# Who sums the conditioning vectors of layer 1: GpSimd in three places, or VectorE alone in the first feed-forward

## The chip, the cores and the metric

The kernel runs on the 8 cores of one Trainium2 chip. Each core has TensorE (matmuls into PSUM), VectorE, ScalarE and GpSimd for element-wise work, and SyncE, which only issues transfers. Every core computes one block of 128 rows of the output; nothing is exchanged between cores. The metric is the device time of the slowest core in microseconds (us).

## The reference, cut to what matters

A decoder of two layers on a sequence of 1024 rows of width 1024, in float32. Layer 0 mixes by latent attention with 8 heads, layer 1 by attention in a window of 128 with 16 heads; each is followed by a gated feed-forward of width 2816. Each sub-layer is scaled and shifted by vectors that come from a conditioning vector `c`:

```python
cond = silu(c)
for i in range(2):
    mod = cond @ ada_w[i] + ada_b[i]
    sh_m, sc_m, g_m, sh_f, sc_f, g_f = split(mod, 6)
    h = x * (1 + sc_m) + sh_m
    y = mixer_i(h)
    x = layer_norm(ALPHA * x + g_m * y, ln_mix_g[i], ln_mix_b[i])
    h = x * (1 + sc_f) + sh_f
    y = (silu(h @ w_gate) * (h @ w_up)) @ w_down
    x = layer_norm(ALPHA * x + g_f * y, ln_ffn_g[i], ln_ffn_b[i])
```

The twelve vectors of `mod` are numbered (layer, 0 to 5) in the order of the split. Each is a product of a row of 1024 numbers with a 1024 x 1024 matrix.

## The kernel before

**The modulation vectors.** A vector is not made by TensorE's contraction alone. Its matrix is read in eight slices of 128 x 1024 (`KC` is 8). A step multiplies one slice by a column of `cond`, one number to a partition, and adds it to an accumulator of 128 x 1024. After eight steps a matmul with `ones` adds the partitions and lays the vector out on all of them: the *fold* (L615 to L623), in two halves. `fold_out` (L1446) turns the result into a gate, or into a scale (two instructions to a half) or shift of rows. The two vectors of the first mixer, (0, 0) and (0, 1), are made by VectorE at the start. Of the rest, `POOL_VECS` belong to GpSimd (eight, numbered P0 to P7) and `DVE_VECS` to VectorE (two, D0 and D1). GpSimd's step (`ada_step`, L1728) is a multiply (L1739), an add (L1742) and the load of the slice after the next into the same one of two buffers. VectorE's step (`add_ada1`, L1513) is one instruction that multiplies and adds (L1520); its slices are loaded by SyncE between weight tiles.

**Weights in two parts.** Every product is made from float32 operands split in a rounded part and a rest (`hi` and `lo`), three matmuls in place of one (`three`, L389). A weight tile of 128 x 2048 lands in `w_raw`, ScalarE rounds it to `w_hi` (L915), and VectorE subtracts to get `w_lo` (L1239, "the split"). Four tiles are split by GpSimd (`POOL_SPLIT`). There are three slots for `w_hi` and `w_lo`, so a tile is rounded only when TensorE is done with the one before it in its slot.

**Orders.** Each engine runs one list of instructions in program order, and the lists meet in semaphores. Nothing is scheduled at run time, so the order in the text of each engine's function is the order of its work, and an instruction that waits holds back all behind it.

**The first feed-forward** handles two token tiles (`t` 0 and 1) and 11 weight blocks `b`; unit `u` is 2b + t, and two units make a pair. For TensorE (L691 to L708) a unit is half 0 of gate and up, the transposes of the unit before (`ff_transposes`), half 1, then the down-projection of the unit before. VectorE's list (L1523 to L1556) is, for unit `u`: `ft_lo` of the unit before (L1526), for which `down` waits; in an odd unit the split of the next block's first gate-up tile; `ff` (L1544); a split, in an even unit that of this block's down tile, in an odd one that of the next block's second gate-up tile; then a fold, if `FOLD_AFTER` names the unit. VectorE's two steps of a pair are both in the odd unit, each behind a split. The second feed-forward has one token tile and no modulation work.

**GpSimd's list** has its first nine steps, then in the attention two steps per head, each behind a multiplication of `prob` (L1766), then the rows and the residual input `xo` (L1788 to L1795), steps until the first layer norm's rows and residuals (`scale_rows`, `residual`), steps through the first feed-forward, and the eight steps of P7, cut up around the splits, the residual and the window attention of layer 1. The fold of P6 is in the window attention, that of P7 behind its output projection.

## Time and profile before

| what | value |
|---|---|
| three runs | 795.32, 800.72, 805.99 us, median 800.72 |
| profiled execution | slowest core (core 2) 806.9 us from first to last instruction, the other cores 772.5 to 796.3; no time is listed for it beside this span |
| mean granted clock of TensorE | 0.878 on core 2, 0.911 to 0.948 on cores 4 to 7 |
| busy on core 2 | TensorE 686 us, VectorE 531, GpSimd 477, ScalarE 317 |
| chain that ended last | TensorE 51%, VectorE 29%, transfers 8%, waits for nothing visible 5% |
| transfers | 152.15 MB, 189 GB/s over the span |

Stages on core 2: attention with 8 heads from 135 to 294 us, output projection and first norm to 345, first feed-forward to 571, norm and layer 1's projections to 620, window attention and output projection to 690, norm and second feed-forward to 797.

A row of the timeline has the start in us, the duration in us, engine, source line, operation, output<-inputs with their shapes, a count, and in brackets how long the engine was idle before it and what ended that. A row of a window has the stretch, its length, then for each engine the busy us and in brackets the number of instructions (TensorE's matmuls, its weight loads, VectorE, ScalarE, GpSimd; or one engine alone, where it is asked for), the granted clock as a share of full speed, the DMA engines' busy share and GB/s. A row by source line has minimum/median/maximum duration in ns; a row of groups ends in busy us, mean ns, and idle time before. A matmul's duration is modelled and longer than its distance to the next, so its starts are what counts.

### The profile page before, as it was taken

Reading aid. Unit: us, or ns where it says so; the run is one execution under the profiler, and the core shown is the slowest. Engines: PE = TensorE matmul, PEld = TensorE weight load, DVE = VectorE, ACT = ScalarE, POOL = GpSimd, SP = SyncE. Lnnn points to the kernel's source line nnn. Section 1 sums busy time; section 2 is a strip of 40 time slices with the busy share of each in tenths; the row PEclk is TensorE's granted clock in tenths of the full one; section 3 lists DMA queues with packets and bytes.
Section 4 is the critical chain, followed back from the end, with each engine's and each line's share of the span. In section 5 each row is a group of like instructions: output and inputs, shape, how many; then the busy total and the mean of one; then the engine's idle time right before and its main releaser. Section 6 shows DMA issues by size and latency. Waiting matters only on the chain.

```text
span 806.9 us, 8061 instructions; the slowest of 8 cores (772.5 to 806.9 us)
## 1 busy us (share of the span) xinstructions
PE 686.3 (85%) x3038; PEld 540.1 (67%) x3038; DVE 531.1 (66%) x536; ACT 317.4 (39%) x422; POOL 476.5 (59%) x338
## 2 busy tenths in 40 slices
PE   0378787999999998698888989899897898889994
PEld 0378785678787885476666667777666665668873
DVE  4657664353535354976777777665898447898986
...
GB/s 265 344 205 161 149 166 96 27 130 53 99 60 104 53 114 201 130 242 286 185 255 288 288 240 285 277 210 227 164 182 157 79 0 105 308 348 344 346 347 26
DMA packets 29644, 152.15 MB, mean 189 GB/s; under 512 B 3827, under 2 KB 3875, under 8 KB 18598
## 3 DMA queue, kind: packets, MB, share of 16 engines
...
q8 instruction: 24, 0.39, 0.2%
...
## 4 chain that ended last, share of the span: by engine, by line
PE 51%; DVE 29%; DMA 8%; issue 5%; ACT 4%; POOL 1%; SPq 1%; DVEq 0%; ACTq 0%
PE ps L390 14%; PE ps L392 12%; PE ps L391 12%; DVE w_lo L1239 12%; DVE ada_acc L1520 4%; DVE ht L1499 3%; DMA xg<-in_xt 3%; DMA w_raw<-in_w_gu 2%; DMA xa<-in_xo 2%; PE ps L571 2%; ACT w_hi L915 2%; PE ps L552 2%; DVE ht L1497 2%; PE ps L557 2%; DMA ada<-in_ada_w 2%
## 5 line engine op out<-in xcount | busy, mean ns | idle before, releaser
L1239 DVE TENSOR_TENSOR w_lo<-w_raw,w_hi 128x2048 fp32r<-128x2048 f32 (+2 forms) x85 | 218.6, 2576 | 64.8 <-ACT w_hi L915 64.3
L915 ACT ACTIVATE w_hi<-w_raw 128x2048 fp32r<-128x2048 f32 (+2 forms) x89 | 166.4, 1874 | 89.8 <-PE ps L392 80.7
L1742 POOL TENSOR_TENSOR acc<-acc,ada_raw 128x1024 f32<-128x1024 f32 x64 | 179.7, 2808 | 23.3 <-DMA acc<-in_ada_b 18.6
L390 PE MATMUL ps<-w_hi,ht_hi 128*128 128x512 f32 x296 | 127.6, 431 | 21.8 <-DVE w_lo L1239 15.7
L392 PE MATMUL ps<-w_hi,ht_lo 128*128 128x512 f32 x296 | 122.4, 414 | 0.0
L391 PE MATMUL ps<-w_lo,ht_hi 128*128 128x512 f32 x296 | 122.1, 413 | 0.0
L1739 POOL TENSOR_SCALAR ada_raw<-ada_raw,cond 128x1024 f32<-128x1024 f32 x64 | 93.5, 1460 | 22.4 <-DMA ada_raw<-in_ada_w 20.7
L390 PEld LDWEIGHTS ps<-w_hi,ht_hi 128*128 128x128 f32 x296 | 59.8, 202 | 42.8 <-DVE w_lo L1239 18.2
L392 PEld LDWEIGHTS ps<-w_hi,ht_lo 128*128 128x128 f32 x296 | 59.7, 202 | 13.4
L391 PEld LDWEIGHTS ps<-w_lo,ht_hi 128*128 128x128 f32 x296 | 60.2, 203 | 11.7 <-issue 0.3
L390 PE MATMUL ps<-w_hi,ft_hi 128*128 128x512 f32 x132 | 54.3, 411 | 9.3 <-DVE ft_lo L1526 9.3
L1766 POOL TENSOR_SCALAR prob<-prob,row_inv 128x1024 f32<-128x1024 f32 (+1 forms) x16 | 17.0, 1061 | 69.2 <-DVE row_inv L1399 69.2
L392 PE MATMUL ps<-w_hi,ft_lo 128*128 128x512 f32 x132 | 52.7, 399 | 0.0
L391 PE MATMUL ps<-w_lo,ft_hi 128*128 128x512 f32 x132 | 52.6, 399 | 0.0
L1726 POOL DMA_DIRECT2D ada_raw<-in_ada_w x64 | 38.4, 600 | 18.4 <-POOL acc L1742 18.4
L1392 DVE TENSOR_REDUCE row_max<-ps 128x1 f32<-128x1024 f32 (+1 forms) x16 | 18.5, 1158 | 45.9 <-PE ps L557 45.9
L1044 ACT ACTIVATE prob<-ps,neg_max 128x1024 f32<-128x1024 f32 (+1 forms) x16 | 17.0, 1061 | 71.6 <-DVE neg_max L1393 71.6
L1520 DVE SCALAR_TENSOR_TENSOR ada_acc<-ada_raw,cond,ada_acc 128x1024 f32<-128x1024 f32 x16 | 43.4, 2712 | 0.0
L390 PEld LDWEIGHTS ps<-w_hi,ft_hi 128*128 128x128 f32 x132 | 25.6, 194 | 20.0 <-issue 11.7
L1108 ACT ACTIVATE ft_hi<-ps 128x256 fp32r<-128x256 f32 x33 | 12.4, 375 | 65.8 <-PE ps L674 65.8
L1721 POOL TENSOR_TENSOR w_lo<-w_raw,w_hi 128x2048 fp32r<-128x2048 f32 x4 | 18.9, 4716 | 29.6 <-ACT w_hi L915 29.5
L1127 ACT ACTIVATE silu<-ps 128x256 f32<-128x256 f32 x33 | 12.7, 384 | 57.2 <-PE ps L392 57.1
...
## 6 DMA issues: line engine op xcount, KB each, us to landing
...
ada_raw<-in_ada_w POOLq DMA_DIRECT2D x64, 512.0 KB, 4.2
...
ada<-in_ada_w SPq DMA_DIRECT2D x16, 512.0 KB, 10.6
...
ada_raw<-in_ada_w SPq DMA_DIRECT2D x16, 512.0 KB, 5.2
...
```

Source lines behind the costliest of these rows:

```text
L390: pe.matmul(out, stat[0], mov[0], start=first, stop=False, skip_group_check=True)
L391: pe.matmul(out, stat[0], mov[1], start=False, stop=False, skip_group_check=True)
L392: return pe.matmul(out, stat[1], mov[0], start=False, stop=last, skip_group_check=True)
L915: act.activation(w_hi[:, SLOT[n], 0:width], land[LAND[n]][:, 0:width], ACT.Copy).then_inc(w_rounded, 1)
L1239: dve.tensor_tensor(w_lo[:, SLOT[n], 0:width], land[LAND[n]][:, 0:width], w_hi[:, SLOT[n], 0:width].bitcast(F32), ALU.subtract).then_inc(w ...
L1392: own(dve.tensor_reduce(row_max[:, col:col + 1], banks(2 * t)[:, t * P:SEQ], AX, ALU.max))
L1499: dve.scalar_tensor_tensor(ht[t][:, half(k)], ht[t][:, half(k)], rstd[:, t:t + 1], shift[:, half(k)], ALU.mult, ALU.add).then_inc(h_ok[t] ...
L1520: dve.scalar_tensor_tensor(ada1_acc[:, v, :], ada1_raw[:, k % 2, :], cond[:, kc:kc + 1], ada1_acc[:, v, :], ALU.mult, ALU.add).then_inc(ad ...
L1721: pool.tensor_tensor(w_lo[:, SLOT[n], 0:W[n][2]], land[LAND[n]][:, 0:W[n][2]], w_hi[:, SLOT[n], 0:W[n][2]].bitcast(F32), ALU.subtract).the ...
L1726: pool.dma_start(ada_raw[:, s % 2, :], A["ada_w"][layer, which, s % KC]).then_inc(ada_in[s % 2], 16)
L1739: own(pool.tensor_scalar(raw, raw, cond[:, kc:kc + 1], 1.0, ALU.mult, ALU.mult))
L1742: ins = pool.tensor_tensor(total, total, raw, ALU.add)
```

## The change

VectorE takes all six vectors of layer 1, GpSimd keeps the four of layer 0. VectorE's steps are all in the first feed-forward, 48 in place of 16: `ADA_STEPS` gives three to unit 1, then three to each even and two to each odd unit up to 19. They come behind the unit's last split, ahead of its fold. Their slices go to four buffers, the two of GpSimd and the two of VectorE, and are loaded by GpSimd's queue, each when the buffer's step is done (`load_late`). SyncE's queue has weights only, and waits for the 48th step ahead of the bias row of layer 1. GpSimd takes three steps per head in the attention instead of two, the last of which stands between the `prob` multiplications of two heads, and so is done with its 32 steps when the attention ends. In the first feed-forward it clears accumulators, loads, and does its residuals; in layer 1 it has no steps left. The folds come after units 1, 4, 8, 11, 14 and 17; the one in the window attention goes, that behind the output projection stays.

```diff
-POOL_VECS = [(0, 2), (0, 4), (0, 3), (0, 5), (1, 0), (1, 2), (1, 3), (1, 5)]
-DVE_VECS = [(1, 1), (1, 4)]
-ACCS = 4
-FOLDS = [("P", 0), ("P", 1), ("P", 2), ("P", 3), ("D", 0), ("P", 4), ("P", 5), ("D", 1), ("P", 6), ("P", 7)]
+POOL_VECS = [(0, 2), (0, 4), (0, 3), (0, 5)]
+DVE_VECS = [(1, 1), (1, 0), (1, 2), (1, 4), (1, 3), (1, 5)]
+FOLDS = [("P", v) for v in range(4)] + [("D", v) for v in range(6)]
 FI = {f: n for n, f in enumerate(FOLDS)}
-FOLD_AFTER = {5: ("P", 3), 11: ("D", 0), 13: ("P", 4), 17: ("P", 5), 19: ("D", 1)}
+FOLD_AFTER = {1: ("P", 3), 4: ("D", 0), 8: ("D", 1), 11: ("D", 2), 14: ("D", 3), 17: ("D", 4)}
+ADA_STEPS = [0, 3] + [3, 2] * 9 + [0, 0]
...
+        late_raw = [t[:, k, :] for t in (ada_raw, ada1_raw) for k in range(2)]
+        late_acc = [ada1_acc[:, k, :] for k in range(2)] + [t[:] for t in acc]
...
-            first = WT["w_dn", 0, 1]
-            between = {first + 3 * (k // 2) + k % 2: k for k in range(2 * KC)}
             for n in range(4, len(W)):
                 load_w(n)
-                if n in between:
-                    k = between[n]
-                    v, kc = divmod(k, KC)
-                    layer, which = DVE_VECS[v]
-                    if kc == 0:
-                        sp.wait_ge(acc1_zero, v + 1)
-                        sp.dma_start(ada1_acc[0:1, v, :], A["ada_b"][layer, which]).then_inc(ab1_in, 16)
-                    if k >= 2:
-                        sp.wait_ge(ada1_used, k - 1)
-                    sp.dma_start(ada1_raw[:, k % 2, :], A["ada_w"][layer, which, kc]).then_inc(ada1_in[k % 2], 16)
-                if n == first + 3 * KC:
-                    sp.wait_ge(ada1_used, 2 * KC)
+                if n == WT["w_qkv", 0]:
+                    sp.wait_ge(ada1_used, 6 * KC)
...
-                    src = acc[f[1] % ACCS][:, half(i)]
+                    src = acc[f[1]][:, half(i)]
                 else:
                     pe.wait_ge(ada1_used, KC * (f[1] + 1))
-                    src = ada1_acc[:, f[1], half(i)]
+                    src = late_acc[f[1]][:, half(i)]
...
-                    for i in range(2):
-                        fold_half(FOLDS[8], i, ps[:, 6 + i, :])
...
-                else:
-                    pe.wait_ge(fold_free, 7 + j)
...
-                return fold_free, 2 * (FI[f] if FI[f] < 3 else FI[f] - 5) + 2
-            gate_of = [("P", 0), ("P", 3), ("P", 5), ("P", 7)]
-            rows_of = [[("P", 1), ("P", 2)], [("D", 0), ("P", 4)], [("D", 1), ("P", 6)], []]
+                return fold_free, 2 * min(FI[f], 3) + 2
+            gate_of = [("P", 0), ("P", 3), ("D", 2), ("D", 5)]
+            rows_of = [[("P", 1), ("P", 2)], [("D", 0), ("D", 1)], [("D", 3), ("D", 4)], []]
...
-                        dve.wait_ge(ab1_in, 16 * (v + 1))
-                    dve.wait_ge(ada1_in[k % 2], 16 * (k // 2 + 1))
-                    dve.wait_ge(ada1_used, k)
-                    dve.scalar_tensor_tensor(ada1_acc[:, v, :], ada1_raw[:, k % 2, :], cond[:, kc:kc + 1],
-                                             ada1_acc[:, v, :], ALU.mult, ALU.add).then_inc(ada1_used, 1)
+                        dve.wait_ge(ab1_in, 16 * (6 if v == 5 else 5))
+                    slot, before = k % 4, 2 * KC if k % 4 < 2 else 0
+                    dve.wait_ge((ada_in + ada1_in)[slot], 16 * (before + k // 4 + 1))
+                    if k:
+                        dve.wait_ge(ada1_used, k)
+                    dve.scalar_tensor_tensor(late_acc[v], late_raw[slot], cond[:, kc:kc + 1], late_acc[v],
+                                             ALU.mult, ALU.add).then_inc(ada1_used, 1)
...
-                        if 2 < u < 2 * KC + 2:
-                            add_ada1(u - 3)
...
-                        if t and 2 <= u < 2 * KC + 2:
-                            add_ada1(u - 2)
+                        for k in range(sum(ADA_STEPS[:u]), sum(ADA_STEPS[:u + 1])):
+                            add_ada1(k)
...
-            fold_out(FOLDS[8], 0, ps[:, 6, :], fold_free)
             window_inverses(1)
-            fold_out(FOLDS[8], 1, ps[:, 7, :], fold_free)
...
-                raw, total = ada_raw[:, s % 2, :], acc[q % ACCS][:]
+                raw, total = ada_raw[:, s % 2, :], acc[q][:]
                 if kc == 0:
-                    if q >= ACCS:
-                        pool.wait_ge(fold_mm, 2 * FI["P", q - ACCS] + 2)
                     pool.memset(total, 0.0).then_inc(acc_zero, 1)
                     pool.wait_ge(acc_zero, q + 1)
-                    pool.dma_start(acc[q % ACCS][0:1, :], A["ada_b"][layer, which]).then_inc(ab_in, 16)
+                    pool.dma_start(acc[q][0:1, :], A["ada_b"][layer, which]).then_inc(ab_in, 16)
...
-                    ada_step(early + 2 * h + t)
+                    ada_step(early + 3 * h + t)
+                if h < HEADS - 1:
+                    ada_step(early + 3 * h + 2)
...
+            def load_late(k):
+                layer, which = DVE_VECS[k // KC]
+                if k >= 4:
+                    pool.wait_ge(ada1_used, k - 3)
+                pool.dma_start(late_raw[k % 4], A["ada_w"][layer, which, k % KC]).then_inc((ada_in + ada1_in)[k % 4], 16)
+            def load_late_b(v):
+                layer, which = DVE_VECS[v]
+                pool.dma_start(late_acc[v][0:1, :], A["ada_b"][layer, which]).then_inc(ab1_in, 16)
+            pool.wait_ge(fold_mm, 2 * 3)
+            for v in range(2, 5):
+                pool.memset(late_acc[v], 0.0).then_inc(acc1_zero, 1)
             pool.wait_ge(y_mm[1], 2)
             for v in range(2):
-                pool.memset(ada1_acc[:, v, :], 0.0).then_inc(acc1_zero, 1)
-            for s in range(early + 2 * HEADS, 4 * KC):
-                ada_step(s)
+                pool.memset(late_acc[v], 0.0).then_inc(acc1_zero, 1)
+            pool.wait_ge(acc1_zero, 5)
+            for v in range(5):
+                load_late_b(v)
+            for k in range(4):
+                load_late(k)
...
-            for s in range(4 * KC, steps - KC):
-                ada_step(s)
+            for k in range(4, 4 * KC):
+                load_late(k)
+            pool.wait_ge(fold_mm, 2 * FI["P", 3] + 2)
+            pool.memset(late_acc[5], 0.0).then_inc(acc1_zero, 1)
+            pool.wait_ge(acc1_zero, 6)
+            load_late_b(5)
+            for k in range(4 * KC, 6 * KC):
+                load_late(k)
             pool.wait_ge(fold_mm, 2 * FI["D", 1] + 2)
             pool.dma_start(bo_row[:], A["b_o"]).then_inc(bo_in, 16)
-            late = steps - KC
-            for s in range(late, late + 2):
-                ada_step(s)
             split(POOL_SPLIT[2])
...
             residual(0, 1)
-            for s in range(late + 2, late + 5):
-                ada_step(s)
             for j in range(WKV):
...
                 pool.tensor_tensor(sprob[:, j % 2], sprob[:, j % 2], inv, ALU.mult).then_inc(sp_ok, 1)
-            for s in range(late + 5, steps):
-                ada_step(s)
```

## Rows read from the trace of the kernel before

**Rows 1.** Windows of the whole span, three stages

```profile
345.00:571.00 226.00, 202.94 (x820) 155.77 (x820) 158.57 (x105) 75.78 (x76) 183.70 (x108) 0.94 0.77 252
...
620.00:690.00 70.00, 63.84 (x235) 44.41 (x233) 38.40 (x65) 28.84 (x69) 35.22 (x22) 0.73 0.26 87
...
690.00:797.00 107.00, 99.82 (x455) 80.22 (x454) 90.76 (x67) 74.13 (x62) 14.14 (x6) 1.00 0.88 307
```

**Rows 2.** By source line, then groups by form: VectorE's adds

```profile
L1520 DVE SCALAR_TENSOR_TENSOR ada_acc<-ada_raw,cond,ada_acc x16: 1272/2758/3440, 371.3 to 531.0; 128x1024 f32<-128x1024 f32 x16
...
L1261 DVE SCALAR_TENSOR_TENSOR acc<-ada,cond,acc 128x1024 f32<-128x1024 f32 x14 | 19.2, 1372 | 5.9 <-DMA ada<-in_ada_w 5.0
```

**Rows 3.** Timeline of TensorE in the first feed-forward: start us, us, what

```profile
448.95 0.39 PE L390 MATMUL ps<-w_hi,ht_hi 128*128 128x512 f32 x1
...
454.73 0.47 PE L390 MATMUL ps<-w_hi,ft_hi 128*128 128x512 f32 x1
...
457.57 1.88 PE L623 MATMUL ps<-ada_acc,ones 128*128 128x512 f32 x4
...
467.83 0.47 PE L390 MATMUL ps<-w_hi,ft_hi 128*128 128x512 f32 x1 [1.33 <-DVE ft_lo L1526]
...
470.64 0.39 PE L390 MATMUL ps<-w_hi,ht_hi 128*128 128x512 f32 x1
...
473.50 0.48 PE L390 MATMUL ps<-w_hi,ht_hi 128*128 128x512 f32 x1
```

**Rows 4.** Timeline of ScalarE, then VectorE, for the same pair

```profile
449.21 1.92 ACT L915 ACTIVATE w_hi<-w_raw 128x2048 fp32r<-128x2048 f32 x1 [3.40 <-PE ps L392]
...
451.16 2.29 DVE L1239 TENSOR_TENSOR w_lo<-w_raw,w_hi 128x2048 fp32r<-128x2048 f32 x1 [4.85 <-ACT w_hi L915]
```

**Rows 5.** Timeline of VectorE: first stage, then first feed-forward

```profile
13.33 4.09 DVE L1261 SCALAR_TENSOR_TENSOR acc<-ada,cond,acc 128x1024 f32<-128x1024 f32 x3 [1.47 <-DMA ada<-in_ada_w]
...
368.72 0.42 DVE L1526 TENSOR_TENSOR ft_lo<-ps,ft_hi 128x256 fp32r<-128x256 f32 x1 [0.70 <-ACT ft_hi L1108]
...
465.34 0.69 DVE L1458 SCALAR_TENSOR_TENSOR row_s<-ps,ln_g 128x512 f32<-128x512 f32 x1
...
565.26 0.42 DVE L1526 TENSOR_TENSOR ft_lo<-ps,ft_hi 128x256 fp32r<-128x256 f32 x1 [1.14 <-ACT ft_hi L1108]
```

**Rows 6.** Late first feed-forward: a window, then the timeline of TensorE

```profile
520.00:530.00 10.00, 10.00 (x36) 7.36 (x35) 9.12 (x6) 3.18 (x4) 9.11 (x6) 0.81 0.43 159
...
521.95 0.43 PE L390 MATMUL ps<-w_hi,ft_hi 128*128 128x512 f32 x1
```

**Rows 7.** DMA issues: KB each, median us to landing

```profile
ada_raw<-in_ada_w POOLq DMA_DIRECT2D x64, 512.0 KB, 4.2
```

**Rows 8.** Timeline of GpSimd, then TensorE, around the attention

```profile
162.19 1.12 POOL L1766 TENSOR_SCALAR prob<-prob,row_inv 128x1024 f32<-128x1024 f32 x1 [1.52 <-DVE row_inv L1399]
...
167.14 0.60 POOL L1726 DMA_DIRECT2D ada_raw<-in_ada_w  x1 [0.30 <-POOL acc L1742]
...
179.42 1.12 POOL L1766 TENSOR_SCALAR prob<-prob,row_inv 128x1024 f32<-128x1024 f32 x1 [3.11 <-DVE row_inv L1399]
...
316.38 2.18 POOL L1795 TENSOR_SCALAR xa<-xa 128x1024 f32<-128x1024 f32 x2 [14.97 <-DMA xa<-in_xo]
...
169.65 1.25 PE L571 MATMUL ps<-ident,prob 128*128 128x128 f32 x8
```

**Rows 9.** Window for `ht`, timeline of VectorE, chain of waits, after first feed-forward

```profile
576.30:585.00 8.70, 8.39 (x4) 0.69 0.19 62
...
576.37 0.75 DVE L1497 SCALAR_TENSOR_TENSOR ht<-res,mean_var,row_s 128x512 f32<-128x512 f32 x1
...
630.60 2.74 DVE L1607 TENSOR_TENSOR sk_rest<-sk,sk_split 128x256 fp32r<-128x256 f32 x2
...
644.91 3.71 PE ps L623 x4
...
682.03 4.35 DVE L1239 TENSOR_TENSOR w_lo<-w_raw,w_hi 128x2048 fp32r<-128x2048 f32 x1 [1.19 <-ACT w_hi L915]
```

## Prediction

> **What bounds the kernel now.** I began with the span by stage and engine [rows 1]. TensorE looks busy everywhere, but its busy time is modelled, so I asked how long the same work takes where nothing holds it. In the second feed-forward GpSimd is nearly idle and TensorE runs at granted clock 1.00. In the first, 184 us of GpSimd work lie beside 159 us of VectorE work: GpSimd multiplies and adds the modulation vectors. A VectorE add of 1024 columns has a median of 2.76 us there, against a mean of 1.37 in the kernel's first stage [rows 2]. Then I took single units (one weight block, one token tile) apart on TensorE [rows 3], and on ScalarE and VectorE [rows 4]. A unit without stalls is 470.64 - 467.83 = 2.81 us of down-projection, 473.50 - 470.64 = 2.86 for the first gate-up half with the transposes, and 2.85 for the second (the same twelve matmuls): 8.52 us. A pair (both token tiles) is 17.0 us, while nine pairs, from the even tile's `ft_lo` at 368.72 to that at 565.26, take 196.5 us, 21.8 each [rows 5]. So the first feed-forward waits for VectorE, 4 to 5 us a pair.
>
> **VectorE's adds in the first feed-forward.** There are 16 before and 48 after; GpSimd's arithmetic there goes. An add must be priced without GpSimd beside it: three in a row took 4.09 us [rows 5], 1.36 each, the wait for the one before included. I take that, as it is the same instruction on the same shapes; the bounds are 1.27, the shortest in this stage, and 2.76, today's median [rows 2]. The count looks like a gain: three splits at 2.29, four small operations at 0.4 and five adds at 1.36 are 15.3 us a pair, under TensorE's 17.0.
>
> But the order matters. In an even unit VectorE does `ff`, the split of the down weights, then three adds, and only then `ft_lo`, for which TensorE's next down-projection waits. The split can't be early: its slot is free when the odd unit begins (448.95 [rows 3]), ScalarE rounds at 449.21 and VectorE splits from 451.16 to 453.45 [rows 4]. Before, the down-projection starts at 454.73, without a wait for `ft_lo` [rows 3]. With three adds (4.1 us) `ft_lo` runs from 457.6 to 458.0 and the down-projection starts at 458.1, 9.15 us after the odd unit began. TensorE then needs down, two gate-up halves and down again, 2.81 + 2.86 + 2.85 + 2.81 = 11.3 us, until the next odd unit begins and the ring closes: a pair is 9.15 + 11.3 = 20.5 us. VectorE's other half fits: from 458.0 two splits, `ff` and two adds are 2.2 + 0.4 + 2.2 + 2.7 = 7.5 us, so the odd `ft_lo` is done by 466, and TensorE wants it at 466.6. So the ring gives most of the freed time back: nine pairs are 184.5 us.
>
> **Folds.** A scale fold is four operations of 0.69 (2.6 us, starts overlapping), a shift or gate fold two (1.3) [rows 5]. After an even unit VectorE has them behind the adds, in the ring; after an odd one TensorE's matmuls cost 1.8 (1.88 less overlap [rows 3]). Within the nine pairs: 2.6 (D0, unit 4) + 1.3 (D1, 8) + 1.8 (D2, 11) + 2.6 (D3, 14) + 1.8 (D4, 17) = 10.1. Together 194.6. From about 520 on this core the granted clock was 0.81, and a matmul that took 0.39 us takes 0.43 [rows 3, 6]. 11.3 us of TensorE in the ring become 12.5 by the durations and 13.9 by the clock, 1.2 to 2.6 us more for each of the last three pairs; I take 1.6, near the durations: 199.5 against 196.5, **+3 us**. Ends: -6 (adds at 1.27, clock 1.00) and +38 (adds at 2.76: 1.4 x 3 x 9). The first pair gets three adds and a gate fold that it had not, against the contention that it loses; I take nothing, between -2 and +3.
>
> **Transfers.** A pair moves three weight tiles and five half-size tiles, about what it moves now, at a DMA share of 0.77 where the second feed-forward holds 0.88 [rows 1]. GpSimd's loads land in 4.2 us in the median [rows 7]. In the ring a buffer is freed at about 7 us and needed at 24.9, 17 us later; the tightest is the second add of the odd unit, with 8.5, and it has 0.6 us to spare. No wait, at the worst 1 us a pair. SyncE's queue loses its waits for adds among the weight loads, but waits for the 48th add ahead of `b_row`; behind it stand the `w_qkv` tiles. That add is in unit 19 and the next slot is free only then: nothing. GpSimd's `b_o` load stands behind the late loads, well before its use: nothing.
>
> The Trainium skill (SBUF — State Buffer, section Who interferes with whom) says that a VectorE instruction with two SBUF inputs contends with a GpSimd instruction that reads SBUF, and that the later one blocks fully. By that rule the adds should be free once GpSimd only issues loads; the trace agrees with 2.76 against 1.37. The page's warning that VectorE can starve the writing of descriptors for GpSimd's own DMAs speaks against the change; 4.2 us to landing, beside this much VectorE work, doesn't show it.
>
> **GpSimd in the attention.** It has three steps per head instead of two. A step is a multiply, an add and a load, 4.4 us (from 163.31, when head 1's `prob` is done, to 167.74). GpSimd idles 1.5 us ahead of that `prob`, so it comes 2.9 us late; three further heads have 3.1 us of idle time, as head 2 at 179.42, and come 1.3 us late, 7 us in all. But TensorE takes head 1's `prob` at 169.65, 6.3 us after it was done [rows 8]. The lateness hides there: **0**, and +7 if the cover were gone. After the attention no `ada_raw` load stands ahead of `xo`, for which GpSimd waits 15 us with all others behind it [rows 8]: **-1** (0 to -3).
>
> **Behind the first feed-forward.** GpSimd's last eight steps go. Four `ht` operations of the norm took 8.39 us where one alone takes 0.75: 5.4 us. `sk_rest` took 2.74 for two, of 256 columns each, where 0.8 is free: 2.0. The fold of a shift in the window part, 3.71. The split at 682.03, 4.35 where 2.29 is free: 2.1 [rows 4, 9]. TensorE waits for the first, second and fourth, and does the third: **-13.2**. GpSimd's own splits there stay and still block. Ends: -8 (the race between such a split and the norm turns against us) and -18 (TensorE, idle for less time, keeps a higher clock).
>
> **Sum.** +3 - 1 - 13 = -11 on the span of 806.9: 796, or 0.986 of it. The three runs have a median of 800.72, below the profiled span; 0.986 x 800.72 = **790 us**. Less than 2% (16 us) can't be told from no change here.
>
> **Rivals.**
> 1. The adds find gaps, and TensorE sets the pair. For: VectorE's sum is under 17.0. Against: the adds stand ahead of `ft_lo`. Nine pairs at 17.0 and two thirds of the folds are 160, 39 us under my 199.5: 751; if the ring is half as tight as drawn, 770. Chance 0.13 for 750 to 778.
> 2. The clock: 0.73 in the window part on this core, 1.00 later [rows 1]. At 0.85 its 63.8 us of TensorE would be 9 us shorter: 781. The other way as likely: 799. Chance 0.17, halved.
> 3. GpSimd bounds the attention, and TensorE waits for `prob`: +7, 797. Chance 0.10.
> 4. Slower: the adds aren't freed, because GpSimd goes on issuing a load for each. At today's 2.76 us an add the ring is 4.2 us longer: +38, 828; halfway, 809. It turns the forecast to a loss from 1.8 us an add. Against: nothing of GpSimd's reads SBUF there once its residuals are done. Chance 0.10.
>
> My forecast, 781 to 800, has 0.50.
>
> **Range and chances.** 770 to 808 takes in rivals 2 and 3 and parts of 1 and 4. Faster by over 2% (under 784.7): rival 1, half of 2 and a little of the forecast, 0.31. Slower (over 816.7): half of rival 4 and something for what I don't see, 0.08. Within: 0.61.
>
> **What the profile after would show.** Adds of 1.3 to 1.4 us; pairs of 20.5 us with TensorE waiting for `ft_lo` at the even unit's down-projection, more after the folds of units 4 and 14; `prob` late, and no wait of TensorE for it; `ht` at 0.75 us behind. It would be wrong if pairs were near 17 or above 22, or the time behind shrank by under 8 us.

## The result and the profile after

The changed kernel has a median of 800.75 us (797.52 to 804.12, 20 runs), the one before 799.24 (20 runs beside them): a ratio of 1.0054, with a 95% interval from 1.0036 to 1.0072. The forecast was 790 us, 0.986. The change costs about 4 us where 11 were to be gained. In some executions one die's cores show a lower granted clock than the other's; the ratios leave these out, while the medians are over all runs.

One profile of each kernel isn't enough here: the granted clock differs from core to core and from run to run. Each kernel was therefore profiled a second time, the two on different chips, and the stages are compared by the median over the eight cores. The stages are cut at VectorE's first and last row maximum of the attention, at the `ft_lo` operations of the feed-forwards, and at the first row maximum of the window part.

| stage, us | before | before, again | after | after, again |
|---|---|---|---|---|
| attention | 139.6 | 139.5 | 126.7 | 138.2 |
| from it to the first `ft_lo` | 65.2 | 65.3 | 62.5 | 62.9 |
| first feed-forward, first pair | 18.4 | 17.9 | 29.6 | 29.7 |
| the next nine pairs | 194.1 | 194.0 | 198.7 | 200.7 |
| last unit | 4.4 | 4.7 | 4.2 | 4.2 |
| to the window part | 62.7 | 64.2 | 57.7 | 57.8 |
| to the second feed-forward | 69.1 | 68.9 | 66.3 | 66.2 |
| second feed-forward | 81.5 | 81.6 | 90.4 | 81.6 |

Six rows repeat between the two profiles of a kernel. By their means the change costs 11.5 us in the first pair and 5.7 in the next nine, and gains 2.6 ahead of the first feed-forward, 0.4 in its last unit, 5.7 and 2.8 behind it: +5.7 us in all. The runs give 0.0054 x 799.24 = 4.3. Attention and second feed-forward don't repeat; the clock sets them, and the section on the forecast comes back to it.

**Windows.** The same stretches of core 2 as in [rows 1], in the profile after (us; busy and count of TensorE, its weight loads, VectorE, ScalarE, GpSimd; granted clock, DMA share, GB/s):

```profile
345.00:571.00 226.00, 194.01 (x755) 151.45 (x754) 149.40 (x132) 68.36 (x68) 29.18 (x50) 0.89 0.68 237
...
620.00:690.00 70.00, 62.58 (x279) 45.30 (x278) 42.11 (x70) 38.58 (x77) 18.56 (x11) 0.90 0.41 133
...
690.00:797.00 107.00, 96.97 (x386) 79.10 (x384) 84.32 (x63) 62.34 (x52) 4.37 (x2) 0.84 0.72 247
```

GpSimd's 184 us in the first feed-forward have become 29, VectorE has 149 instead of 159, and TensorE gets 755 matmuls into the stretch instead of 820. Both element-wise engines do less, and the stage is longer.

**The adds**, by source line and form (ns, shortest, median and longest), answering to [rows 2]:

```profile
L1510 DVE SCALAR_TENSOR_TENSOR acc<-ada_raw,cond,acc x32: 1277/1284/1287, 416.2 to 556.2; 128x1024 f32<-128x1024 f32 x32
...
L1510 DVE SCALAR_TENSOR_TENSOR ada_acc<-ada_raw,cond,ada_acc x16: 1277/1284/3219, 340.2 to 409.9; 128x1024 f32<-128x1024 f32 x16
```

Their median falls from 2758 to 1284 ns. The longest is not much shorter than before: 3219 ns, in the first group, which begins at 340.2.

**An even unit**, from the timeline of VectorE and then TensorE on core 2, answering to [rows 3, 4]:

```profile
404.93 2.29 DVE L1227 TENSOR_TENSOR w_lo<-w_raw,w_hi 128x2048 fp32r<-128x2048 f32 x1 [4.32 <-ACT w_hi L903]
...
407.14 4.06 DVE L1510 SCALAR_TENSOR_TENSOR ada_acc<-ada_raw,cond,ada_acc 128x1024 f32<-128x1024 f32 x3
...
411.12 0.42 DVE L1516 TENSOR_TENSOR ft_lo<-ps,ft_hi 128x256 fp32r<-128x256 f32 x1
...
411.68 0.47 PE L382 MATMUL ps<-w_hi,ft_hi 128*128 128x512 f32 x1 [2.45 <-DVE ft_lo L1516]
```

Split, three adds, `ft_lo`, down-projection, one behind the other. TensorE stands for 2.45 us at the head of the down-projection. Before, in the pair of [rows 3], it did not wait there; between 340 and 600 us of core 2 its waits for `ft_lo` added up to 6.4 us, and now to 33.0.

**The first pair** (VectorE, then GpSimd, then TensorE):

```profile
334.60 0.42 DVE L1516 TENSOR_TENSOR ft_lo<-ps,ft_hi 128x256 fp32r<-128x256 f32 x1 [1.29 <-ACT ft_hi L1096]
...
340.20 8.75 DVE L1510 SCALAR_TENSOR_TENSOR ada_acc<-ada_raw,cond,ada_acc 128x1024 f32<-128x1024 f32 x3
...
350.07 0.41 DVE L1516 TENSOR_TENSOR ft_lo<-ps,ft_hi 128x256 fp32r<-128x256 f32 x1
...
358.13 2.29 DVE L1227 TENSOR_TENSOR w_lo<-w_raw,w_hi 128x2048 fp32r<-128x2048 f32 x1 [7.33 <-ACT w_hi L903]
...
364.32 0.42 DVE L1516 TENSOR_TENSOR ft_lo<-ps,ft_hi 128x256 fp32r<-128x256 f32 x1
...
337.97 3.30 POOL L1769 TENSOR_SCALAR xa<-res,rstd,neg_mean 128x1024 f32<-128x1024 f32 x1
...
341.36 3.23 POOL L1770 TENSOR_TENSOR xa<-xa,ln_g 128x1024 f32<-128x1024 f32 x1
...
344.66 3.20 POOL L1771 TENSOR_TENSOR xa<-xa,ln_b 128x1024 f32<-128x1024 f32 x1
...
350.62 0.77 PE L382 MATMUL ps<-w_hi,ft_hi 128*128 128x512 f32 x1 [4.71 <-DVE ft_lo L1516]
```

The three adds of unit 1 take 8.75 us instead of 4.06. Beside them lie GpSimd's three large operations of the second residual (`xa`), which read SBUF. `ft_lo` of unit 1 comes at 350.07, and TensorE's down-projection has waited 4.71 us for it. Then its first matmul takes 0.77 us; the windows show why (first the one ahead of the wait, then the one behind it; the third column from the right is the granted clock):

```profile
335.00:345.00 10.00, 10.00 (x42) 7.43 (x41) 9.90 (x6) 2.58 (x3) 9.73 (x5) 0.97 0.84 281
...
350.00:358.00 8.00, 7.38 (x21) 5.92 (x22) 0.81 (x3) 1.82 (x1) 1.11 (x3) 0.62 0.79 276
```

The clock had been 0.97 and is 0.62 after the wait, so part of that stretch ran at the lower level, 1.2 GHz. The next split waits 7.33 us for ScalarE's `w_hi`, and ScalarE waits for these matmuls.

**Behind the first feed-forward** the four `ht` operations of tile 0's norm are at 0.75 us each, as forecast [rows 9]. Not so those of tile 1 (core 3, VectorE, GpSimd, TensorE):

```profile
583.83 3.46 DVE L1485 SCALAR_TENSOR_TENSOR ht<-res,mean_var,row_s 128x512 f32<-128x512 f32 x1
...
590.23 4.87 DVE L1487 SCALAR_TENSOR_TENSOR ht<-ht,rstd,row_b 128x512 f32<-128x512 f32 x1
...
581.72 5.02 POOL L1707 TENSOR_TENSOR w_lo<-w_raw,w_hi 128x2048 fp32r<-128x2048 f32 x1 [42.15 <-ACT w_hi L903]
...
589.73 4.81 POOL L1707 TENSOR_TENSOR w_lo<-w_raw,w_hi 128x2048 fp32r<-128x2048 f32 x1
...
595.15 1.11 PE L631 MATMUL ps<-ident,ht 128*128 128x128 f32 x4 [4.89 <-DVE ht L1487]
```

Two of them take 3.46 and 4.87 us beside GpSimd's two splits of weights, and TensorE waits 4.89 us for them. That isn't new. The same two operations in the first profile before (core 2):

```profile
596.30 4.52 DVE L1497 SCALAR_TENSOR_TENSOR ht<-res,mean_var,row_s 128x512 f32<-128x512 f32 x1
...
603.75 4.87 DVE L1499 SCALAR_TENSOR_TENSOR ht<-ht,rstd,row_b 128x512 f32<-128x512 f32 x1
```

Over both profiles of a kernel the four operations take 11 to 13 us on 9 of 16 cores before and on 13 of 16 after, and 3.0 to 3.3 us on the others.

### The profile page after: what moved, and what is told of

It reads as the page before. It is cut to its first block, busy times and chain, and to the rows that moved or that the text cites. A ratio compares the mean times of both kernels' runs of the same rounds, so it can differ in the third digit from the quotient of the medians.

```text
span 800.2 us, 8057 instructions; the slowest of 8 cores (785.9 to 800.2 us)
## 1 busy us (share of the span) xinstructions
PE 671.2 (84%) x3038; PEld 534.1 (67%) x3038; DVE 522.4 (65%) x568; ACT 314.6 (39%) x422; POOL 332.0 (41%) x292
## 4 chain that ended last, share of the span: by engine, by line
PE 56%; DVE 18%; DMA 7%; issue 6%; ACT 5%; POOL 5%; SPq 1%; DVEq 0%; ACTq 0%; POOLq 0%
PE ps L382 16%; PE ps L383 15%; PE ps L384 15%; DVE w_lo L1227 4%; ACT w_hi L903 3%; DMA xg<-in_xt 3%; DVE acc L1510 2%; POOL acc L1726 2%; DVE ht L1487 2%; DMA xa<-in_xo 2%; DVE ada_acc L1510 2%; DMA ada<-in_ada_w 2%; PE ps L563 1%; PE ps L395 1%; PE ps L544 1%
## 5 line engine op out<-in xcount | busy, mean ns | idle before, releaser
L1227 DVE TENSOR_TENSOR w_lo<-w_raw,w_hi 128x2048 fp32r<-128x2048 f32 (+2 forms) x85 | 200.3, 2361 | 74.3 <-ACT w_hi L903 74.1
L1789 POOL DMA_DIRECT2D ada_raw<-in_ada_w x48 | 25.3, 529 | 173.3 <-DVE acc L1510 119.3
L382 PE MATMUL ps<-w_hi,ft_hi 128*128 128x512 f32 x132 | 61.2, 464 | 35.9 <-DVE ft_lo L1516 35.9
L1726 POOL TENSOR_TENSOR acc<-acc,ada_raw 128x1024 f32<-128x1024 f32 x32 | 83.0, 2594 | 4.9 <-DMA acc<-in_ada_b 2.5
L382 PEld LDWEIGHTS ps<-w_hi,ht_hi 128*128 128x128 f32 x296 | 60.3, 204 | 24.4 <-DVE w_lo L1227 3.9
L384 PEld LDWEIGHTS ps<-w_hi,ht_lo 128*128 128x128 f32 x296 | 59.7, 202 | 13.2
L382 PEld LDWEIGHTS ps<-w_hi,ft_hi 128*128 128x128 f32 x132 | 29.8, 226 | 47.4 <-issue 39.1
L383 PE MATMUL ps<-w_lo,ft_hi 128*128 128x512 f32 x132 | 59.9, 454 | 0.0
L384 PE MATMUL ps<-w_hi,ft_lo 128*128 128x512 f32 x132 | 59.8, 453 | 0.0
L1510 DVE SCALAR_TENSOR_TENSOR acc<-ada_raw,cond,acc 128x1024 f32<-128x1024 f32 x32 | 41.0, 1283 | 2.1
L1723 POOL TENSOR_SCALAR ada_raw<-ada_raw,cond 128x1024 f32<-128x1024 f32 x32 | 37.1, 1160 | 2.9 <-DMA ada_raw<-in_ada_w 2.2
L382 PE MATMUL ps<-w_hi,h_hi 128*128 128x320 f32 (+1 forms) x80 | 28.0, 349 | 9.5 <-DVE h_lo L1262 6.8
L384 PEld LDWEIGHTS ps<-w_hi,ft_lo 128*128 128x128 f32 x132 | 30.0, 228 | 7.1
```

What stands on the lines that cost most here:

```text
L382: pe.matmul(out, stat[0], mov[0], start=first, stop=False, skip_group_check=True)
L383: pe.matmul(out, stat[0], mov[1], start=False, stop=False, skip_group_check=True)
L384: return pe.matmul(out, stat[1], mov[0], start=False, stop=last, skip_group_check=True)
L1227: dve.tensor_tensor(w_lo[:, SLOT[n], 0:width], land[LAND[n]][:, 0:width], w_hi[:, SLOT[n], 0:width].bitcast(F32), ALU.subtract).then_inc(w ...
L1510: dve.scalar_tensor_tensor(late_acc[v], late_raw[slot], cond[:, kc:kc + 1], late_acc[v], ALU.mult, ALU.add).then_inc(ada1_used, 1)
L1723: own(pool.tensor_scalar(raw, raw, cond[:, kc:kc + 1], 1.0, ALU.mult, ALU.mult))
```

## The experiments

In each, unless it says otherwise, the edit is to the changed kernel. Medians of stages are over the eight cores of the profiled run.

### Both kernels profiled again

> The unchanged kernel before, profiled once more, since its first profile (span 806.9) lies above the median of its runs. Theory (six cores of the attention at granted clock 0.82 and about 140 us are typical, and the first profile is only a little slow elsewhere): attention again 139 to 141 us on most cores, second feed-forward 80 to 82 us at clock 1.00, span near 800, the 7 us of difference in the window part. Rival (the first profile was unusual in its attention): attention near 125 us on most cores; then the gain of the changed kernel there is not a gain.

808.72 us, beside runs of 800.13 to 812.67 on the same chip; medians in the table. Attention: 137.8 to 141.3 us on all eight cores. The first profile's attention was typical on six cores, and its two at 125 us were not. The window part didn't account for the difference in span: that stage took 68.9 us here too.

> The unchanged changed kernel, profiled once more. Theory now held after before_3steps and adds_before_split (a core's attention takes 125 to 127 us at granted clock 1.00 and 138 to 141 us at about 0.81, in either kernel; the clock of a core there is not set by the change): some cores of this profile may show about 140 us, as they did with the adds moved. Rival (GpSimd's pace keeps the clock at 1.00 in this kernel): 126.7 us on all eight again. First feed-forward 231 to 238 us, first pair near 29.5, in either case.

814.83 us, beside 798.41 to 825.37 of before on this chip. Attention: 137.8 to 140.0 us. The rival falls: GpSimd's pace doesn't keep the clock at 1.00. First pair 28.2 to 29.8, as in the first profile.

### The third step per head alone

In the kernel before:

```diff
-                    ada_step(early + 2 * h + t)
+                    ada_step(early + 3 * h + t)
+                if h < HEADS - 1:
+                    ada_step(early + 3 * h + 2)
...
-            for s in range(early + 2 * HEADS, 4 * KC):
+            for s in range(early + 3 * HEADS - 1, 4 * KC):
```

> The kernel before with GpSimd's third step per head in the attention alone (steps 25 to 31 move from the first feed-forward into the attention; nothing else changes). Theory (GpSimd then bounds the attention, and TensorE, slowed, keeps granted clock 1.00): attention 126 to 127 us on all eight cores at clock 1.00, 12 to 14 us less than before; the first feed-forward a few us shorter, since 7 steps of GpSimd are gone from it; the second feed-forward loses clock as it did in the changed kernel if that loss hangs on the attention. Whole: 10 to 20 us less if the clock isn't lost later, within 5 us if it is. Rival (the gain in the attention came from the rest of the change, or was a state of the profiled run): attention 139 to 141 us, whole within 3 us.

Ratio 0.9888 (0.9761 to 1.0014), so no difference is shown in the total. Attention 139.6 us in the median, 137.7 to 141.2 over the cores: my theory of that moment was wrong, and the rival right. But the stage behind it fell from 65.2 to 62.9, so nearly all that the changed kernel gains there (62.5 and 62.9) comes from this part alone. The nine pairs, 195.8, were not shorter for seven steps less in them.

### The adds ahead of the split

```diff
+                        if t == 0:
+                            for k in steps:
+                                add_ada1(k)
                         if u < 2 * NF - 1:
                             split(WT["w_dn", 0, b] + 2 * t)
-                        for k in range(sum(ADA_STEPS[:u]), sum(ADA_STEPS[:u + 1])):
-                            add_ada1(k)
+                        if t:
+                            for k in steps:
+                                add_ada1(k)
```

(`steps` is the same range.)

> The changed kernel with one move: in an even unit VectorE's three adds stand ahead of the split of the down weights, in the 4 us in which it waits for ScalarE's w_hi, instead of behind it. Theory (the ring through split, three adds, ft_lo and the down-projection sets the pair): nine pairs fall from 204 us to 164 to 170 at clock 1.00, and the whole by 30 to 40 us. If the denser TensorE work brings the clock to 0.81 in the stage, nine pairs come to 185 to 195 and the whole falls by 8 to 20 us. Rival (VectorE's adds, or the loads behind them, bound the pair by their count and not by their place): nine pairs stay at 198 or above and the time within 5 us.

795.21 us (777.87 to 811.58) beside 805.66 (800.13 to 812.67) of before; the runs spread too far for a ratio. By the stage it is plain: nine pairs have a median of 172.2 us, against 198.7 and 200.7, so 26.5 and 28.5 less for a reordering. Three clean pairs of core 2 are 17.0 us each. Its timeline of VectorE:

```profile
405.09 0.42 DVE L1532 TENSOR_TENSOR ff<-silu,ps 128x256 f32<-128x256 f32 x1 [1.59 <-ACT silu L1115]
...
405.43 4.06 DVE L1510 SCALAR_TENSOR_TENSOR ada_acc<-ada_raw,cond,ada_acc 128x1024 f32<-128x1024 f32 x3
...
409.41 2.29 DVE L1227 TENSOR_TENSOR w_lo<-w_raw,w_hi 128x2048 fp32r<-128x2048 f32 x1
...
412.40 0.42 DVE L1516 TENSOR_TENSOR ft_lo<-ps,ft_hi 128x256 fp32r<-128x256 f32 x1 [0.69 <-ACT ft_hi L1096]
```

`ff`, three adds, the split, and then VectorE is idle for 0.69 us until ScalarE has `ft_hi`. Nothing stands between the split and `ft_lo` any more. The same 48 adds, with the same loads, so neither their number nor the transfers set the pair of the changed kernel: their place does. The 164 to 170 us of the theory were for clock 1.00; the five cores at 0.98 or 0.99 in the stage have 167.2 to 172.4, the two at 0.87 have 178.1 and 179.1. What is over isn't taken apart, but VectorE now does wait for loads, on core 2 for 13.7 us in seven waits, where it had no such wait in the changed kernel. The first pair is still 27.1 us.

### The adds without their length

```diff
-                    dve.scalar_tensor_tensor(late_acc[v], late_raw[slot], cond[:, kc:kc + 1], late_acc[v],
+                    dve.scalar_tensor_tensor(late_acc[v][:, 0:8], late_raw[slot][:, 0:8], cond[:, kc:kc + 1], late_acc[v][:, 0:8],
```

> The changed kernel with each of VectorE's 48 adds in the first feed-forward cut to 8 of its 1024 columns, so the sums of these vectors are left out but for those columns; every wait, load and fold stays. Theory (the length of the adds is what sets the pair, by the ring): nine pairs from 204 us to 160 to 168 at clock 1.00, as TensorE's 17.0 plus folds; first pair 18 to 24. The whole 30 to 45 us less, 15 to 25 if the granted clock falls in the stage. Rival (the waits for the loads, or the folds' waits, set the pair): nine pairs stay above 190.

Ratio 0.9567 (0.9459 to 0.9675). The sums of these vectors are left out but for 8 columns. Nine pairs 175.3 us: what the ring cost is in the adds' length, and taking it away altogether gives little more than moving the adds did. Here the medians (175.3 and 172.2) mix clocks, four cores at 0.86 or 0.87 here and two there. At 0.98 or more the nine pairs are 164.9 to 172.0 us here and 167.2 to 172.4 there, at 0.87 or below 178.7 to 179.6 and 178.1 to 179.1. So the 160 to 168 for clock 1.00 was a little low. The first pair is 23.6 us, still 5 more than before. VectorE's row for the adds of unit 1 (core 0):

```profile
354.01 6.01 DVE L1510 SCALAR_TENSOR_TENSOR ada_acc<-ada_raw,cond,ada_acc 128x8 f32<-128x8 f32 x3
...
370.53 0.88 DVE L1510 SCALAR_TENSOR_TENSOR ada_acc<-ada_raw,cond,ada_acc 128x8 f32<-128x8 f32 x3
```

Three operations on 8 columns take 6.01 us; three more in unit 2, with GpSimd's residuals done, take 0.88. So the time of unit 1's adds in this kernel is waiting for GpSimd, not adding.

### First adds in unit 2

```diff
-ADA_STEPS = [0, 3] + [3, 2] * 9 + [0, 0]
+ADA_STEPS = [0, 0] + [3, 2] * 9 + [3, 0]
```

> The changed kernel with one move: the three adds of unit 1 go to unit 20, so that the first adds come with unit 2, when GpSimd has done more of its residuals. Theory (the first pair is 11 us longer since its three adds block on GpSimd's reads and delay ft_lo): first pair from 29.7 to 20 to 24 us, the last pair 2 to 4 us longer as it takes three adds, whole 3 to 8 us less. Rival (the first pair waits for weights or for the norm of the second tile, whatever the adds do): first pair stays at 28 or more, whole within 2 us or slower.

847.24 us (845.12 to 854.33) beside 805.66 of before: 5% slower, which neither theory nor rival had. The first pair did fall, to 22.0 us on all cores, but the nine others rose to 225.3. TensorE's waits in the stage on core 2 (us in total, times, longest), first in the changed kernel:

```profile
PE ps L382 <- DVE ft_lo L1516: 33.0, 11, 4.7
```

and in this one:

```profile
PE ps L382 <- DVE ft_lo L1516: 21.7, 7, 3.1
...
PE ps L615 <- DVE ada_acc L1510: 14.1, 2, 8.4
...
PE ps L615 <- DVE acc L1510: 11.7, 3, 7.1
```

The two last lines are new. L615 is the fold's matmul. With every sum one unit later or two, five of them end in the very unit behind which TensorE folds them, and TensorE's queue stands in front of sums that VectorE adds last in that unit. Waits of 25.8 us on this core, and pairs of 25.1 to 32.0 us that hold a fold, where clean ones take 20.2.

### The same with the folds one unit later

```diff
-FOLD_AFTER = {1: ("P", 3), 4: ("D", 0), 8: ("D", 1), 11: ("D", 2), 14: ("D", 3), 17: ("D", 4)}
+FOLD_AFTER = {1: ("P", 3), 5: ("D", 0), 9: ("D", 1), 12: ("D", 2), 15: ("D", 3), 18: ("D", 4)}
```

> Adds from unit 2 as before, and the folds of the five VectorE vectors one unit later each (units 5, 9, 12, 15 and 18), so that TensorE's fold matmuls find their sums ready. Theory (the 50 us by which adds_from_unit2 was slower were TensorE's waits for sums that ended in the fold's own unit: 25.8 us in them directly, and pairs of 27 to 32 us after each): pairs back to 21 to 24.5 us, first pair near 22 as there, against 29.7 in the changed kernel; first feed-forward 222 to 230 us, whole 3 to 9 us less than the changed kernel. Rival (the later start itself costs: the pairs with three adds in the even unit fall otherwise): pairs stay above 24.5, whole slower than the changed kernel.

Nine pairs 200.8, first pair 22.0, the whole feed-forward 228.5 in the sum of the medians against 232.5 and 234.6. So the loss of the run above was the folds' waits, shown by undoing them alone. The total, 810.26 us (799.54 to 816.25) beside 811.71 (798.41 to 825.37) of before, doesn't resolve a few us.

### The residuals without their length

GpSimd's arithmetic between the first norm and the late loads, cut to 8 columns (`c`), so that what the next norm adds to its input is left out but for these; the two row scalings and the first operation of each residual are cut in the same way:

```diff
-                own(pool.tensor_tensor(xa[t][:], xa[t][:], ln_g[s % 2][:], ALU.mult))
-                pool.tensor_tensor(xa[t][:], xa[t][:], ln_b[s % 2][:], ALU.add).then_inc(xa_ok[t], 1)
+                c = slice(0, 8 if s == 0 else D)
...
+                own(pool.tensor_tensor(xa[t][:, c], xa[t][:, c], ln_g[s % 2][:, c], ALU.mult))
+                pool.tensor_tensor(xa[t][:, c], xa[t][:, c], ln_b[s % 2][:, c], ALU.add).then_inc(xa_ok[t], 1)
```

> The changed kernel with GpSimd's arithmetic behind the first norm (two row scalings and six operations of the two residuals) cut to 8 of 1024 columns; the residual that the next norm adds is left out but for those. VectorE's three adds of unit 1 stay where they are. Theory (of the first pair's 11.4 us, contention is the larger part: the three adds took 8.75 us where 4.06 is free, and other VectorE work there is held too): the three adds take 4.1 us, first pair 23 to 25.5 instead of 29.7. Rival (the adds' own place ahead of ft_lo is all of it; the blocks were hidden): first pair 28 to 30. Nine pairs 199 to 201 in either case, whole 4 to 6 us less by the theory, nothing by the rival.

First pair 22.1 us on all eight cores, 7.6 less than with the residuals. This goes past the theory's 23 to 25.5. The timeline of VectorE:

```profile
330.05 0.42 DVE L1516 TENSOR_TENSOR ft_lo<-ps,ft_hi 128x256 fp32r<-128x256 f32 x1 [1.53 <-ACT ft_hi L1096]
...
335.17 4.05 DVE L1510 SCALAR_TENSOR_TENSOR ada_acc<-ada_raw,cond,ada_acc 128x1024 f32<-128x1024 f32 x3
...
340.35 0.41 DVE L1516 TENSOR_TENSOR ft_lo<-ps,ft_hi 128x256 fp32r<-128x256 f32 x1
...
352.10 0.42 DVE L1516 TENSOR_TENSOR ft_lo<-ps,ft_hi 128x256 fp32r<-128x256 f32 x1
```

The three adds take 4.05 us. `ft_lo` of unit 1 comes 10.3 us after that of unit 0, where it took 15.5. The next one follows after 11.75, where it took 14.25, though nothing of GpSimd's arithmetic lay in that stretch in the changed kernel. Here is the window behind the down-projection that there began after the 4.71 us wait:

```profile
340.00:346.00 6.00, 6.00 (x28) 4.80 (x27) 1.27 (x4) 2.30 (x2) 0.05 (x1) 1.00 0.94 350
```

Clock 1.00 instead of 0.62. ScalarE's next `w_hi` starts 3.07 us after that down-projection does, and started 5.56 us after it in the changed kernel: these are the 2.5 us. So contention costs 5.2 us directly and 2.5 more by the clock that falls behind the wait. The nine pairs are unchanged at 201.1. The total, 810.54 us (807.20 to 815.65) beside 809.97 (802.91 to 814.39) of before, can't show 7 us.

### GpSimd's last eight steps without their length

In the kernel before:

```diff
-                own(pool.tensor_scalar(raw, raw, cond[:, kc:kc + 1], 1.0, ALU.mult, ALU.mult))
+                c = slice(0, 8 if s >= steps - KC else D)
+                own(pool.tensor_scalar(raw[:, c], raw[:, c], cond[:, kc:kc + 1], 1.0, ALU.mult, ALU.mult))
...
-                ins = pool.tensor_tensor(total, total, raw, ALU.add)
+                ins = pool.tensor_tensor(total[:, c], total[:, c], raw[:, c], ALU.add)
```

> The kernel before with the arithmetic of GpSimd's last eight steps cut to 8 of 1024 columns (their loads, waits and the fold stay; that vector's sum is left out but for those columns). Theory (these steps are what the changed kernel gains behind the first feed-forward): from the last ft_lo to the first window maximum 63.5 us falls to 58, the stage after it from 69 to 66: 8 to 9 us. The fold of a shift in the window part, worth 3.7 in the prediction, stays here, so if it were worth that, the gain here would be 4 us smaller than in the changed kernel. Rival (the gain there came from elsewhere, for instance from loads that are gone): under 3 us.

Ratio 0.9853 (0.9723 to 0.9983). The two stages take 56.1 and 65.3 us: 7.4 less than the mean of the two profiles before in the one, and 3.7 in the other, 11.1 together. The changed kernel gets 8.5. The fold of a shift in the window part stays here, and no loss of 3.7 us shows for it: its stage is 65.3 us, and the changed kernel's, without it, 66.3. On core 2 the race of tile 1's norm with the splits ends well (VectorE, then GpSimd):

```profile
590.57 1.06 DVE L1497 SCALAR_TENSOR_TENSOR ht<-res,mean_var,row_s 128x512 f32<-128x512 f32 x1
...
583.82 4.67 POOL L1721 TENSOR_TENSOR w_lo<-w_raw,w_hi 128x2048 fp32r<-128x2048 f32 x1 [2.34 <-ACT w_hi L915]
...
594.57 5.90 POOL L1721 TENSOR_TENSOR w_lo<-w_raw,w_hi 128x2048 fp32r<-128x2048 f32 x1 [3.48 <-ACT w_hi L915]
```

GpSimd's two splits come at 583.82 and 594.57, and between them the norm's operation at 590.57 takes 1.06 us; VectorE is through with the norm at 593.9. In the changed kernel (core 3, above) the two splits lie at 581.72 and 589.73, on top of it. The edit doesn't decide this: the race ends well on four of the eight cores here, where the stage up to the window part takes 54.4 or 54.5 us, and badly on the four others, where it takes 57.6 to 59.3. Why the splits are at times nearer together isn't settled.

### All moves together

```diff
-ADA_STEPS = [0, 3] + [3, 2] * 9 + [0, 0]
+ADA_STEPS = [0, 0] + [3, 2] * 9 + [3, 0]
...
-FOLD_AFTER = {1: ("P", 3), 4: ("D", 0), 8: ("D", 1), 11: ("D", 2), 14: ("D", 3), 17: ("D", 4)}
+FOLD_AFTER = {1: ("P", 3), 5: ("D", 0), 9: ("D", 1), 13: ("D", 2), 15: ("D", 3), 19: ("D", 4)}
```

and the adds of even units ahead of the split, as above.

> All three moves together: the even unit's adds ahead of its split, first adds in unit 2, folds behind odd units only (1, 5, 9, 13, 15, 19). Theory: first pair 20 to 22 us, clean pairs 17.0, a fold's pair 18.8, at granted clock 1.00: first feed-forward 185 to 190 us, whole 765 to 775. Where the clock falls to 0.81 in the stage (pairs of 19.4), 778 to 785. Rival (without stalls the granted clock falls everywhere and gives the gain back): first feed-forward 205 or more on most cores, whole above 790.

768.07 us, ratio 0.953 (0.9467 to 0.9593) to before, and so faster than both kernels, since the changed one is within 1% of before. First pair 18.8, nine pairs 172.0, the feed-forward 195 in the sum of the medians. I had put it at 185 to 190. One thing that holds it up (timeline of VectorE, core 6):

```profile
378.88 1.29 DVE L1510 SCALAR_TENSOR_TENSOR ada_acc<-ada_raw,cond,ada_acc 128x1024 f32<-128x1024 f32 x1 [4.05 <-DMA ada_raw<-in_ada_w]
```

The third add of unit 4, the eighth in all, waits 4.05 us for its load. There are four buffers, and this one is free when the fourth add, the first of unit 3, is done. GpSimd issued the load at once, at 368.81, and it took 10 us to land, in a stretch in which the DMA engines were 94% busy. GpSimd's residuals had been over since 354.7 and didn't hold it. With two adds in unit 2 instead of three the eighth add comes a unit later, while its load still follows the fourth:

```diff
-ADA_STEPS = [0, 0] + [3, 2] * 9 + [3, 0]
+ADA_STEPS = [0, 0, 2, 2] + [3, 2] * 8 + [3, 1]
...
-FOLD_AFTER = {1: ("P", 3), 5: ("D", 0), 9: ("D", 1), 13: ("D", 2), 15: ("D", 3), 19: ("D", 4)}
+FOLD_AFTER = {1: ("P", 3), 7: ("D", 0), 9: ("D", 1), 13: ("D", 2), 15: ("D", 3), 19: ("D", 4)}
```

> As best1, but units 2 and 3 take two adds each, all even units from 4 on three, unit 21 the last one, and the folds stand behind units 1, 7, 9, 13, 15 and 19. Theory (the 4 us wait of the third add of unit 4 for its load, and the splits pressed behind it, cost best1 the 3 to 4 us by which its second and third pairs exceed 17.0 and 18.8): nine pairs from 172 to 167 to 170, whole 2 to 5 us less than best1. Rival (they cost nothing, since the clock or the folds set these pairs): nine pairs 171 to 173, whole within 2 us of best1.

Ratio 0.9419 (0.9331 to 0.9508); nine pairs 167.7 in the median. The stage agrees with the theory's 167 to 170 (two cores at clock 0.86 have 180.4 and 181.2, the other six 165.0 to 172.9); the two totals were measured on different chips and their intervals overlap, so which is the faster isn't shown. TensorE's wait for `ft_lo` in the stage on core 2, which had been 33.0 us in eleven waits:

```profile
PE ps L382 <- DVE ft_lo L1516: 3.5, 3, 1.4
```

## Why the prediction was wrong

**The ring: right, and 3 us short.** The prediction drew split, three adds, `ft_lo`, down-projection, and put nine pairs at 199.5 us. They are 198.7 and 200.7 in the medians. On core 2, where the forecast's start of 196.5 was read, they are 204. What was short is the difference: before's median is 194 and not core 2's 196.5, so the ring costs 5.7 us and not 3. What a pair without a fold takes hangs on the clock. Two such pairs of core 0, second profile after:

```profile
400.69:422.48 21.79, 18.70 (x76) 14.92 (x76) 14.45 (x14) 7.05 (x7) 2.12 (x4) 0.91 0.61 209
...
446.61:466.84 20.23, 17.09 (x76) 13.79 (x76) 14.37 (x14) 7.32 (x8) 2.12 (x4) 0.99 0.78 269
```

At 0.99 it is 20.23 us, where the ring as drawn gives 20.5; most are at 0.85 to 0.92 and take 21.5 to 23.1. The forecast had priced a fallen clock for the last three pairs alone. The down-projection's first matmul in four even units (TensorE, core 0 of the changed kernel's second profile):

```profile
401.25 0.47 PE L382 MATMUL ps<-w_hi,ft_hi 128*128 128x512 f32 x1 [3.98 <-DVE ft_lo L1516]
...
423.04 0.76 PE L382 MATMUL ps<-w_hi,ft_hi 128*128 128x512 f32 x1 [3.10 <-DVE ft_lo L1516]
...
467.40 0.76 PE L382 MATMUL ps<-w_hi,ft_hi 128*128 128x512 f32 x1 [3.13 <-DVE ft_lo L1516]
...
492.05 0.47 PE L382 MATMUL ps<-w_hi,ft_hi 128*128 128x512 f32 x1 [3.10 <-DVE ft_lo L1516]
```

Two of the four start slowly, at 0.76 us instead of 0.47. "More after the folds" held: 22.8 to 24.5 us for the pair with the fold of unit 4, and 24.4 in the median for that of unit 14. The term's ends were added up loosely: by the prediction's own numbers the low one is about -5 instead of -6, and the +38 is a step from the forecast, so that the high one would be +41. Nothing hangs on either.

**The first pair: the step that failed.** The prediction said "I take nothing, between -2 and +3"; it is +11.5. It listed what the pair gets (three adds, a gate fold) and set the contention that it loses against it. But with that contention the pair took only 18.2 us, so there was next to nothing to gain, and the change brings contention of its own: `load_late` puts VectorE's adds beside GpSimd's residuals. Rival 4's "against" names the gap: "nothing of GpSimd's reads SBUF there once its residuals are done". They are done at 347.9 on core 2, and the adds of unit 1 begin at 340.2. By the experiments: 18.2 before; 18.8 with the fold, no adds in unit 1, and those of unit 2 ahead of its split (best1); 22.0 and 22.1 with that unit's three adds in the ring (adds_from_unit2, residual_tiny), so 3.2 for the ring; 29.7 with the residuals beside the adds of unit 1, 7.6 for the contention and the clock behind it. Without contention the three adds of unit 1 cost nothing. The prices of all this stood in the rows: an add beside GpSimd at 2.76 us and free at 1.36. It needed only GpSimd's timeline laid beside the first two units.

**Ahead of the first feed-forward: within its range.** `xo` was to give 1 us (0 to 3). The stage is 2.6 shorter, and before_3steps has nearly all of it alone. I didn't take the wait for `xo` apart, so that it is this wait isn't shown.

**GpSimd in the attention: 0, as forecast, but not all cores alike.** GpSimd has no idle time left ahead of `prob` in the profile after (GpSimd, then TensorE, core 2), where it had 1.52 and 3.11 us [rows 8]:

```profile
164.90 1.13 POOL L1750 TENSOR_SCALAR prob<-prob,row_inv 128x1024 f32<-128x1024 f32 x1
...
182.51 1.12 POOL L1750 TENSOR_SCALAR prob<-prob,row_inv 128x1024 f32<-128x1024 f32 x1
...
183.69 1.09 PE L563 MATMUL ps<-ident,prob 128*128 128x128 f32 x8 [1.51 <-POOL prob L1750]
```

Here TensorE does wait for `prob`, 1.51 us, once on each core of this profile; the prediction had said that it wouldn't. The attention ran at full clock on all of them. In the second profile, at 0.82 to 0.84, no such wait shows. The two cases stand side by side in the kernel before (140 to 280 us of cores 2 and 4, first profile):

```profile
140.00:280.00 140.00, 140.00 (x659) 107.14 (x659) 61.96 (x103) 51.95 (x89) 73.22 (x58) 0.80 0.22 76
...
140.00:280.00 140.00, 140.00 (x761) 107.30 (x761) 70.22 (x117) 58.12 (x102) 84.84 (x67) 1.00 0.24 80
```

141.3 us at clock 0.80, 125.0 at 1.00. With three steps, in one run of best2 (cores 0 and 2):

```profile
140.00:280.00 140.00, 140.00 (x665) 106.46 (x665) 64.47 (x103) 52.89 (x90) 102.80 (x80) 0.83 0.31 98
...
140.00:280.00 140.00, 137.90 (x742) 104.98 (x743) 72.96 (x116) 58.41 (x104) 114.59 (x87) 1.00 0.31 102
```

139.1 us at 0.83, 126.7 at 1.00. So a third step costs 1.7 us where the clock is full, since GpSimd then sets the pace (126.7 to 126.9 us on all eight cores of the first profile after), and nothing where it is 0.8, as on most cores of the other profiles. The change doesn't choose between the two: in the same stretch core 2 is at 1.00 in the first profile after and at 0.83 in the second.

What does choose wasn't found. In the run of best2, cores 2 and 3 are at 1.00 while cores 0 and 1 of the same die are at 0.83. The Trainium skill (TensorE: Matmul & The Clock Gate, section Seeing it yourself) says that three cores of a die with dense matmuls bring the whole die to 13/16 of the clock. The 0.80 to 0.84 of the slow cores agree with that figure; two cores of the same die at 1.00 do not agree with the whole die, and neither do the eight at 1.00 in the first profile after.

**The 9 us of the second feed-forward** in the first profile after (90.4 against 81.5) are clock as well: core 2 had 0.84 there, and 1.00 before [rows 1]. The second profile has 81.6, with six cores at 0.98 to 1.00 between 700 and 780 us. Rival 2 was real for single profiles, and says nothing about the change.

**Behind the first feed-forward: right mechanism, mis-sized.** 8.5 us where 13.2 were forecast, within -8 to -18. The waits were read from core 2 of one profile, and that was the longest core: 69.7 and 72.7 us in the two stages, where the medians are 62.7 and 69.1. The largest term, 5.4 us for tile 0's `ht`, shows it. The four operations took 8.5 us on core 2 but 5.0 on the mean of the eight cores, and take 3.0 now, so the term is 2.0. Last8_tiny gained 11.1 us with the fold's 3.7 still in place, and so with 9.5 of the 13.2 at stake: the other waits gave more than was summed, and which of them isn't taken apart. That the changed kernel got 2.6 less than last8_tiny fits the bound's reason, "the race between such a split and the norm turns against us", as tile 1's norm loses it on 13 of 16 cores here and on 4 of 8 there, for some 3 us of the stage. But before it lost on 9 of 16 too, so that the change makes it likelier isn't shown.

**Slower adds (rival 4)** didn't come: 1284 ns in the median, with 48 loads issued beside them. Nor did waits for loads: VectorE shows none in the stage on any core of either profile after, though the loads took longer to land there than the 4.2 us reckoned with (6.9 us in the median on core 2). The rule of the Trainium skill on two SBUF inputs (SBUF — State Buffer, section Who interferes with whom) held in both directions: adds free beside GpSimd's loads, 8.75 us for three beside its residuals, 4.05 when these are gone, and 6.01 for three that add next to nothing. The first pair's term failed because this was not applied to it.

**The sum.** Forecast 0 + 3 - 1 - 13 = -11. By the stages: +11.5 + 5.7 - 2.6 - 0.4 - 8.5 = +5.7, and the runs say +4.3.

**Rival 1** ("the adds find gaps, and TensorE sets the pair") is not what this change does, but what it could: the gap is ahead of the split, 4 us long, and moving the adds there brings clean pairs to 17.0.
